# The tokens' inverse root applied to the up blocks instead of to the input of the first feed-forward

**Profile.** The page is one execution under the profiler, slowest core; times in us unless marked ns, Lnnn a source line. Parts: engine busy times, 40 slices in busy tenths (PEclk is TensorE's granted clock), DMA queues, the critical chain, the costliest instruction groups (busy, mean ns, idle before and its releaser), DMA issues. The chain is left out here.

```text
span 2175.7 us, 32083 instructions; the slowest of 8 cores (2157.2 to 2175.7 us)
## 1 busy us (share of the span) xinstructions
PE 1796.8 (83%) x13633; PEld 1480.4 (68%) x13633; DVE 1111.5 (51%) x1599; ACT 612.5 (28%) x869; POOL 514.9 (24%) x322
## 2 busy tenths in 40 slices
PE   3976899999999999876997658888876764588798
PEld 2764787788888878754775436666666763588686
DVE  7455224233243332569988356666663666743322
ACT  4223212122121221134544333343322313112111
POOL 2144321332222332003446311111110025400000
PEclk9997999999999999988998756787778975558899
DMA  6132101222101111031121301111105920113694
GB/s 184 30 108 58 49 28 40 58 59 58 37 22 59 58 58 56 4 124 60 49 87 39 119 15 23 34 23 24 22 12 123 231 77 20 44 23 82 226 275 160
DMA packets 194352, 155.55 MB, mean 71 GB/s; under 512 B 88113, under 2 KB 170417, under 8 KB 194210
## 3 DMA queue, kind: packets, MB, share of 16 engines
q1 hardware_dynamic: 194210, 153.50, 25.1%
HBM read 135.31 MB, written 18.16 MB: 71 GB/s over the span
## 5 line engine op out<-in xcount | busy, mean ns | idle before, releaser
L108 PE MATMUL f_up<-l_x_hi,f_w_hi 128*128 128x512 f32 x704 | 282.6, 401 | 17.1 <-DVE l_x_lo L906 9.0
L109 PE MATMUL f_up<-l_x_lo,f_w_hi 128*128 128x512 f32 x704 | 281.1, 399 | 0.0
L110 PE MATMUL f_up<-l_x_hi,f_w_lo 128*128 128x512 f32 x704 | 281.0, 399 | 0.0
L875 DVE SCALAR_TENSOR_TENSOR f_t<-f_up,l_taps,f_t 128x1023 f32<-128x1023 f32 x44 | 56.3, 1279 | 379.7 <-ACT f_t L729 379.7
L892 DVE TENSOR_TENSOR l_h<-f_dn,l_h 128x512 f32<-128x512 f32 x176 | 115.8, 686 | 114.0 <-PE f_dn L110 113.3
L108 PEld LDWEIGHTS f_up<-l_x_hi,f_w_hi 128*128 128x128 f32 x704 | 133.6, 190 | 55.4 <-POOL l_x_lo L810 10.9
L110 PEld LDWEIGHTS f_up<-l_x_hi,f_w_lo 128*128 128x128 f32 x704 | 133.9, 190 | 32.6
L109 PEld LDWEIGHTS f_up<-l_x_lo,f_w_hi 128*128 128x128 f32 x704 | 134.0, 190 | 31.7
L108 PE MATMUL f_dn<-f_a_hi,f_wo_hi 128*128 128x512 f32 x352 | 139.9, 397 | 16.6 <-DVE l_h L892 9.6
L791 POOL TENSOR_TENSOR f_w_lo<-l_ff_w,f_w_hi 128x1024 fp32r<-128x1024 f32 x44 | 111.4, 2552 | 166.8 <-ACT f_w_hi L721 166.7
L109 PE MATMUL f_dn<-f_a_lo,f_wo_hi 128*128 128x512 f32 x352 | 138.5, 393 | 0.0
(11 more groups left out here) (545 smaller groups left out, 3795.9 us busy)
## 6 DMA issues: line engine op xcount, KB each, us to landing
l_ff_w<-ffn_in SPq DMA_DIRECT2D x44, 512.0 KB, 7.1
l_ff_w<-ffn_in SPq DMA_DIRECT2D x22, 1024.0 KB, 12.3
f_wo<-ffn_out SPq DMA_DIRECT2D x11, 1024.0 KB, 6.3
l_ff_wo<-ffn_out SPq DMA_DIRECT2D x11, 1024.0 KB, 6.7
l_mix_w<-w_rkv SPq DMA_DIRECT2D x16, 512.0 KB, 3.9
ch_SV<-scr_vt SPq DMA_DIRECT2D x56, 128.0 KB, 6.5
fn_x<-fnet_fold SPq DMA_DIRECT2D x8, 512.0 KB, 6.5
fn_xr<-x_feat SPq DMA_DIRECT2D x8, 512.0 KB, 5.1
```

What stands on the lines that cost most here:

```text
L108: pe.matmul(out, whi, xhi, start=first, stop=False)
L109: pe.matmul(out, whi, xlo, start=False, stop=False)
L110: return pe.matmul(out, wlo, xhi, start=False, stop=last)
L875: dve.scalar_tensor_tensor(t[u][i][:, 1:S], flat[:, 0:S - 1], c[:, bass.ds(k, 1), 0], t[u][i][:, 1:S], ALU.mult, ALU.add).then_inc(s_conv, 1)
```

**Old kernel.**

| what | value |
|---|---|
| time, median of 3 | 2176.34 us |
| the profiled execution's own time | 2177.46 us |
| its span on the slowest core | 2175.7 us (cores 2157.2 to 2175.7) |
| TensorE matmul busy | 1796.8 us, 83% |
| VectorE busy | 1111.5 us, 51% |
| ScalarE busy | 612.5 us, 28% |
| GpSimd busy | 514.9 us, 24% |
| 206 to 940 us: TensorE / VectorE busy, granted clock | 717.43 / 252.13 of 734 us, 0.99 |
| 140 to 182 us: TensorE busy, granted clock | 20.18 of 42 us, 0.70 |
| 182 to 206 us: TensorE busy, granted clock | 20.35 of 24 us, 0.67 |

**Computes.**

```python
def rms_norm(x, g):
    y = xf * lax.rsqrt(jnp.mean(xf * xf, axis=-1, keepdims=True) + RMS_EPS)
    return (y * g.astype(jnp.float32)).astype(x.dtype)
...
def conv_ffn(h, w_in, conv_w, conv_b, w_out):
    u = h @ w_in
    u = shift_prev(u) * conv_w[0] + u * conv_w[1] + shift_next(u) * conv_w[2] + conv_b
    gate, val = jnp.split(u, 2, axis=-1)
    return (jax.nn.silu(gate) * val) @ w_out
...
        h = h + fourier_mixer(hn, fnet_w_o[j], fnet_b_o[j])
...
        h = h + conv_ffn(rms_norm(h, norm_ffn_g[i]), ffn_w_in[i], ffn_conv_w[i], ffn_conv_b[i], ffn_w_out[i])
```

**Patch.** The mixer keeps its summed squares in `rstd` and no longer computes the root. The feed-forward splits `h` times the norm's weight into high and low parts, multiplies each up block in PSUM by `rstd` on VectorE before the taps, and computes the root within the first step. In that step the loop over the eight feature tiles is outermost: each tile is multiplied into both blocks and both halves before the next. The two matmuls that spread the root to all partitions stand behind tile 5.

```diff
@@ fnet
-        acc = b.sb("acc", [P, S])
+        acc = rstd
...
-                mean_root(act, s["ss"], by_token, ps[:, 7, :], eps, s["root"])
-                act.wait_ge(s["ss"], 2)
-                act.copy(rstd[:, :].rearrange("p (a b) -> p a b", a=2), ps[:, 4:6, :]).then_inc(s["root"], 1)
...
-                inverse_by_token(dve, s["root"], by_token, idn, sq[0], s["diag"])
...
-                pe.wait_ge(s["mem"], M_ALL)
-                pe.wait_ge(s["acc"], KT - 1)
-                sum_by_token(pe, ps[:, 7, :], acc, ones, s["ss"])
-                pe.wait_ge(s["diag"], 1)
-                to_all(pe, ps[:, 4:6, :], ones, sq[0], s["ss"])
@@ feed_forward, ScalarE
                     for i in range(2):
-                        act.wait_ge(s_up, 2 * j + i + 1)
+                        act.wait_ge(s_scl, 2 * j + i + 1)
...
-                split_up(0, 0, True)
                 for k in range(KT):
-                    act.wait_ge(s_y, k + 1)
-                    act.copy(n_hi[:, k, :], y[k % 4][:, :]).then_inc(s_nhi, 1)
+                    if k < 2:
+                        act.copy(w_hi[0][k][:, :, :], w[k][:, :, :]).then_inc(s_whi, 1)
+                    act.activation(n_hi[:, k, :], h[:, k, :], ACT.Copy, scale=gain[:, k:k + 1]).then_inc(s_nhi, 1)
+                    if k == 2:
+                        act.wait_ge(s_mem, 2)
+                        mean_root(act, s_first, by_token, dn[0], eps, s_root)
+                for hf in range(2):
+                    act.wait_ge(s_first, 2)
+                    act.copy(rstd[:, hf * HALF:(hf + 1) * HALF], dn[1 + hf][:, :]).then_inc(s_root, 1)
                 split_up(1, 1, True)
-
-                for i in range(2):
-                    act.wait_ge(s_nlo[i], KT // 2)
                 taps(0, 0, True)
@@ GpSimd
-                split_up(0, 0)
-                for k in range(1, KT, 2):
-                    pool.wait_ge(s_nhi, k + 1)
-                    pool.tensor_tensor(n_lo[:, k, :], y[k % 4][:, :], f32(n_hi[:, k, :]), ALU.subtract).then_inc(s_nlo[1], 1)
+                pool.wait_ge(s_whi, 2)
+                pool.wait_ge(s_wlo, 1)
+                pool.tensor_tensor(w_lo[0][1][:, :, :], w[1][:, :, :], f32(w_hi[0][1][:, :, :]), ALU.subtract).then_inc(s_wlo, 1)
@@ TensorE
-                up_product(0, 0, True)
+                pe.wait_ge(s_mem, 1)
+                sum_by_token(pe, dn[0], rstd, ones, s_first)
+                for k in range(KT):
+                    pe.wait_ge(s_nlo, k + 1)
+                    for i in range(2):
+                        pe.wait_ge(s_wlo, i + 1)
+                        for hf in range(2):
+                            cc = slice(hf * HALF, (hf + 1) * HALF)
+                            mm = three_passes(pe, up[i][:, hf, :], w_hi[0][i][:, k, :], w_lo[0][i][:, k, :], n_hi[:, k, cc],
+                                              n_lo[:, k, cc], k == 0, k == KT - 1)
+                        if k == KT - 1:
+                            mm.then_inc(s_up, 1)
+                    if k == 5:
+                        pe.wait_ge(s_even, 1)
+                        for hf in range(2):
+                            mm = pe.matmul(dn[1 + hf][:, :], ones[:, :], diag[:, hf * HALF:(hf + 1) * HALF], start=True, stop=True)
+                        mm.then_inc(s_first, 1)
                 up_product(1, 1, False)
@@ VectorE
                     flat = up[i][:, :, :].rearrange("p a b -> p (a b)")
+                    dve.wait_ge(s_up, 2 * j + i + 1)
+                    if j == 0:
+                        dve.wait_ge(s_root, 4)
+                    dve.tensor_tensor(flat, flat, rstd[:, :], ALU.mult).then_inc(s_scl, 1)
                     dve.wait_ge(s_tap, 2 * j + i + 1)
...
+                dve.wait_ge(s_whi, 1)
+                dve.tensor_tensor(w_lo[0][0][:, :, :], w[0][:, :, :], f32(w_hi[0][0][:, :, :]), ALU.subtract).then_inc(s_wlo, 1)
                 for k in range(KT):
-                    if k >= 4:
-                        dve.wait_ge(s_nlo[k % 2], k // 2 - 1)
-                    dve.scalar_tensor_tensor(y[k % 4][:, :], h[:, k, :], gain[:, k:k + 1], rstd[:, :], ALU.mult,
-                                             ALU.mult).then_inc(s_y, 1)
-                    if k % 2:
-                        dve.wait_ge(s_nhi, k)
-                        dve.tensor_tensor(n_lo[:, k - 1, :], y[(k - 1) % 4][:, :], f32(n_hi[:, k - 1, :]),
-                                          ALU.subtract).then_inc(s_nlo[0], 1)
+                    dve.wait_ge(s_nhi, k + 1)
+                    dve.scalar_tensor_tensor(n_lo[:, k, :], h[:, k, :], gain[:, k:k + 1], f32(n_hi[:, k, :]), ALU.mult,
+                                             ALU.subtract).then_inc(s_nlo, 1)
+                    if k == 3:
+                        dve.wait_ge(s_mem, 4)
+                        inverse_by_token(dve, s_root, by_token, idn, diag, s_even)
```

More of the change, by code:

```diff
@@ L201, in fnet @@
         ny_hi, ny_lo = (b.sb(n, [P, NS, P], F32R) for n in ("ny_hi", "ny_lo"))
-        om = acc[0:1, 0:FOLD + P]
+        om = b.sb("om", [1, FOLD + P])
         om_hi, om_lo = (b.sb(n, [1, FOLD + P], F32R) for n in ("om_hi", "om_lo"))
@@ L208, in fnet @@
         comb = b.sb("comb", [P, KN], F32R)
-        ones, idn = b.sb("ones", [P, P]), b.sb("idn", [P, P])
-        by_token = b.sb("by_token", [P, S // P])
         ps = b.ps("ps", [P, 8, HALF])
@@ L214, in fnet @@
                  "a_lo", "grp", "p_hi", "p_lo", "wn_hi", "wn_lo", "wf", "w_hi", "w_lo", "pw", "qw", "pe_n", "h1", "h2", "sqh", "acc",
-                 "ss", "root", "diag")
+                 )
         s = {n: b.sem(f"s_{n}") for n in names}
@@ L219, in fnet @@
         s_res = [b.sem(f"s_res{u}") for u in range(2)]
-        M_STAT, M_FOLD, M_MID, M_ALL = 2, 4, 6, 9
+        M_STAT, M_FOLD, M_MID = 2, 4, 6
         def pairs(t, rows=slice(0, P)):
@@ L279, in _ @@
                 pool.memset(om[:, :], 0.0).then_inc(s["mem"], 1)
-                pool.memset(ones[:, :], 1.0).then_inc(s["mem"], 1)
-                identity(pool, idn, s["mem"], 7)
                 pool.wait_ge(s["chi"], 2)
@@ L654, in feed_forward @@
         eps = b.sb("eps", [P, 1])
-        y = [t[0][0], t[1][0], t[0][1], t[1][1]]
         sq, acc, diag = [t[0][0], t[1][0]], t[0][1], t[1][1]
@@ L659, in feed_forward @@
         s_mem = b.sem("s_mem")
-        s_y = b.sem("s_y")
+        s_first = b.sem("s_first")
+        s_root = b.sem("s_root")
+        s_even = b.sem("s_even")
+        s_scl = b.sem("s_scl")
         s_nhi = b.sem("s_nhi")
-        s_nlo = [b.sem(f"s_nlo{i}") for i in range(2)]
+        s_nlo = b.sem("s_nlo")
         s_sq = b.sem("s_sq")
@@ L828, in up_product @@
                             for k in range(KT):
-                                if j == 0:
-                                    pe.wait_ge(s_nlo[k % 2], k // 2 + 1)
                                 mm = three_passes(pe, up[i][:, hf, :], w_hi[u][i][:, k, :], w_lo[u][i][:, k, :],
```

**Forecast.** The prediction took TensorE as the bound of the first feed-forward (busy 717 of 734 us), so its idle time counts. Sum: 2176.3 - 22 (start) + 35 (steps) = 2189 us, range 2174 to 2199.

**Outcome.** Change in run time: +0.58%.

The changed kernel takes 2189.31 us, the median of 8 runs (lowest 2187.70); the kernel before took 2179.35 us in the median of its 8 runs (lowest 2175.68). The ratio is 1.0058 with a 95% interval of 1.0042 to 1.0075: slower by about 12.6 us.

The account below looks back on a forecast made before the run.

Parts of the forecast that it names:

- The start: First feed-forward's start: the up product needs no root, first tile near 158 us, second step near 190; gain 22 us.
- The odd steps: Odd steps with a down product: multiply and exposed tap come 2.6 us later, TensorE waits 1.3 us; loss 10 x 1.3.
- The even steps: Even steps with a down product: block 0 often late as well, put at 2.2 us on average; loss 10 x 2.2.
- The way to the other side: First feed-forward: start gains 27 us because the low clock ends at once, every step waits only 1.2 us (24 us): 2173 us.
- The 8 us that the forecast allowed for the low clock level: First step's up product: its matmuls first run at the low level's 0.42 us spacing for some 8 us, then at 0.23.

**Why the prediction was right.**

The forecast was 2189 us, 12.7 us more than before, as the sum of a gain of 22 us at the start of the first feed-forward and a loss of 35 us in its steps. Measured were 2189.31 us and a ratio of 1.0058 (1.0042 to 1.0075), about 12.6 us. The steps of the first feed-forward alternate: an even step runs the first part of a pair's down product, an odd one the second, and each part is eight groups of matmuls that turn through four PSUM banks, which VectorE's adds set free. The main cause of the slowdown is what the multiply does to VectorE's order there: it stands between the first and the second add of each down part, with ScalarE's tap exposed behind it, so that the PSUM bank for TensorE's sixth group comes free 2.5 us later than before. That costs 32.8 us in the 20 steps on core 3, more than the 22 us won at the start. So the mechanism was as forecast; parts of the numbers were luck, as said below.

- The start, forecast as a gain of 22 us: the first down part began at 235.14 us instead of 257.19 on core 3, so 22.0 us, of which 1.1 had nothing to do with the change (the sum over tokens, ahead of it, happened to start earlier). The up product's first tile came 3.4 us behind that sum instead of 16.5, and the second step started 10.6 us sooner behind the first tile. The up product was done near 186 us, as said; the second step, forecast near 190 us, began at 189.96 us on core 0 and at 187.63 on core 3. The forecast had left out what the stall before it does next: after 3.9 us without a matmul TensorE fell back to the low clock level, which cost 2.7 us on three cores, core 3 among them, and 1.6 on the other five. With the first step's product alone put back to the old order of blocks and tiles, and the rest of the change kept, the kernel had a ratio to before of 1.0059, so the tile order earns nothing; whether the missing root alone does, or the cheaper split of the tiles with it, no run separates.
- The odd steps, forecast at 1.3 us each: 10.91 us became 12.17, so 1.26. The arithmetic was the chain in VectorE's order: 1.23 us of multiply and 1.27 us of exposed tap, less the slack that the sixth group had. With the multiply moved ahead of the first add and nothing else changed, the odd parts took 10.90 us again, with as many multiplies; so in them it is the place, not the work.
- The even steps, forecast at 2.2 us on average: 2.0 us on core 3, but unevenly, 1.7 us in the nine later ones and 4.8 in the first, whose wait of 8.4 us before (19.33 against 10.9 us of work) the forecast had not singled out. The 2.2 us were set without a working, so that they came out near is luck. In all the steps lost 32.8 us, not 35. With the multiply moved ahead of the first add, the nine later even parts still took 12.1 us on average against 11.1 before and 12.8 with the change, and the first kept nearly all of its loss: there VectorE has no idle time at that place, and the multiply's own 1.2 us stays on the way to the second add. So place alone explains 19.1 of the 32.0 us that the steps lost on the core where this was measured.
- The sum of the two: with the multiply left out altogether the steps were back to what they had been, and cores at the usual clock (0.86 to 0.88) took 23.6 us less than before; with the multiply alone added to the old kernel, these cores took 33.8 us more. -23.6 and +33.8 make +10.2, close to the +12.1 us that the whole change cost such cores of another chip.
- The way to the other side, a start that gains 27 us and steps that lose 24, did not happen. The 8 us that the forecast allowed for the low clock level from the first tile are shown by no run: it lasted 5.7 us on core 0, and some 3 us on five of the eight cores, but it came back once after the stall. The two errors go in opposite directions, which is luck as well.

Why the old start was slow bears on the 22 us. In it VectorE's products of two SBUF tiles took 3.3 us each beside GpSimd's subtractions and 1.25 alone, as core 3's rows before the change show (two products in a row, alone and then beside GpSimd):

```profile
164.87 2.51 DVE L902 SCALAR_TENSOR_TENSOR f_t<-l_h,l_ff_gain,l_rstd 128x1024 f32<-128x1024 f32 x2 [5.19 <-PEq L233]
170.60 6.67 DVE L902 SCALAR_TENSOR_TENSOR f_t<-l_h,l_ff_gain,l_rstd 128x1024 f32<-128x1024 f32 x2
172.86 3.32 POOL L810 TENSOR_TENSOR l_x_lo<-f_t,l_x_hi 128x1024 fp32r<-128x1024 f32 x1
```

In the new start GpSimd has one tile instead of six, and the feature tiles come 1.2 us apart once it is done. The Trainium skill, SBUF — State Buffer, section "Who interferes with whom", says that a VectorE instruction with two SBUF inputs contends with a GpSimd instruction that reads SBUF; this case's rows agree, 3.3 against 1.25 us.

After the stall the clock was at the lower of its two levels, 0.43 us from matmul to matmul, for some of the first matmuls of the second step (13 on core 0). The Trainium skill, TensorE: Matmul & The Clock Gate, section "What's actually happening", says that the throttled state is the default and activity releases it; the rows agree, here at a price of 1.6 to 2.7 us.

**What to carry to other kernels.**

An operation on an engine that is busy half the time is not free: look up where it stands in that engine's order, which buffer is released behind it, and how much slack that release has; here 2.5 us of chain met about 1.3 us of slack in 20 steps. If work must be added, put it where the engine already waits; one move of the multiply ahead of an add gave back all of the odd steps' loss, but only 0.7 us of 1.7 in a later even step, where the engine had nothing to wait for at that place. And when two results that used to end one after the other are made to end together, the first consumer's whole chain is exposed once, with the clock's return on top.

**What the runs showed of the hardware that was not expected.**

A stall of 3.9 us was enough to bring TensorE back to the lower clock level: on cores 0, 3 and 5 at once, on the other five after two to four more matmuls at the high one. In the kernel without the multiply the stall was 2.6 us, and seven of the eight cores fell back too; one kept the high level. In the old order of the first step there was no stall there, and no core fell back. The waits of about 1 us in each down part did not lower it; the granted clock from 206 to 940 us on core 3 was 0.98, before 0.99 on the same core.

The same added work can cost less on a slower die. On one chip the multiply alone cost cores 4 to 7 33.8 us, but the total, set by cores 0 to 3, only 18: there the granted clock in the steps was 0.93 to 0.95 instead of 0.98 to 1.00, the odd parts took 11.0 to 11.6 us without any multiply, and with it 12.2 us as on the other die.
